# Rotary half-swap by ScalarE block copies, two tiles at a time, in a float32 transformer block pair

## The chip, the core and the metric

The kernel runs on one core of a Trainium2 chip. The metric is the device time of one execution in microseconds (us), from the first to the last instruction and what lies around it; the number quoted for a kernel is the median of its runs. The engines named below are TensorE (PE, with its weight loads PEld), VectorE (DVE), ScalarE (ACT), GpSimd (POOL) and SyncE (SP, which issues the transfers). They run at the same time, each in the order of its own program, and meet only at semaphores.

## The reference

Two transformer blocks of two layers each, on 256 tokens of width 1024, all in float32. The change touches the first block only, in its input stage: an input projection `u = h @ w_in`, of which some columns are queries and keys with heads of 64, and those are rotated by their position:

```python
def apply_rope(x, positions):
    half = HEAD_DIM // 2                      # 32
    ...
    x1, x2 = xf[..., :half], xf[..., half:]
    return jnp.concatenate([x1 * cos - x2 * sin, x2 * cos + x1 * sin], axis=-1).astype(x.dtype)

def hybrid_layer(x, ...):
    u = rms_norm(x, attn_pre_gain) @ w_in
    qa, ka = apply_rope(qa), apply_rope(ka)           # 8 query heads, 2 key heads
    qb_rot = apply_rope(qb)                           # 8 query heads, kept unrotated as well
    kc, vc = compress(kcb, ...), compress(vcb, ...)   # windows of keys and values through a small MLP
    ks, kw = apply_rope(ksb), apply_rope(kwb)         # 2 + 2 key heads
    ...                                               # attention, output, then a convolutional FFN
```

The rotation needs, for each head, its two halves of 32 exchanged: rotated = x * cos + swapped(x) * sin, with the sign in the sin table.

## The kernel before

Values are held transposed: features on the 128 partitions, the 256 tokens along the free dimension. A tile is 128 output features (two heads of 64) by 256 tokens. The input stage of layer L has 13 such tiles, numbered from `t0`; 11 of them are rotated (`ROPE`, line 177): 0 to 3 are the queries of branch A, 4 and 5 the keys KA and KS, 6 to 9 the queries of branch B, 12 the keys KW. Tiles 10 and 11 feed the compression.

Weights come in chunks, most of 1 MB, two tiles each. SP loads a chunk into one of three `raw` slots. ACT copies it to `whi` (line 609) and DVE subtracts to `wlo` (line 959), so that a float32 product is made of three passes in a reduced format; these two steps are called a split below, and `split_to(c)` does all the splits up to chunk c. There are four split slots, and a chunk's slot is free once PE has summed the chunk four before. PE multiplies a tile (lines 1537 and 1540) into a PSUM bank whose two halves ACT and DVE then bring together: ACT copies the second half to `low` (`low_copy`, line 616), DVE adds the two into `U1` (`tile_sum`, line 967). A tile's bank, one of four, is free when `tile_out` has counted the tile four before.

In the first block each engine runs through steps c = 0 to 12 (lines 711, 1134, 1725), about one chunk a step, with splits three chunks ahead: in chunk numbers of a layer, 0 to 5 are tiles 0 to 11, 6 and 7 the value projections, 8 is tile 12, then come early gate tiles 0 (chunk 9), the first compression weights (10), early gate tiles 1 (11), the second compression weights (12) and early gate tiles 2 and 3. In layer 0 the splits of steps 0 to 3 stand behind that step's tile sums (`early`), elsewhere ahead of them.

Rotary work of tile t belongs to step `rope_step(t)`, 1 to 5 for the first ten tiles and 9 for tile 12. PE multiplies the tile by a 128 x 128 permutation (`swap`, i to i xor 32) into bank 6 or 7 (line 1755). POOL makes `cq` = tile * cos (line 1440). DVE makes `tm` = bank * sin (line 1109) and adds `cq` and `tm` into the tile's place or, for tiles 6 to 9, into `QR` (line 1112). `cq` and `tm` have two buffers of one tile. Three of the keys are then also copied by ACT with their two heads exchanged (`KSW`, lines 745 and 746), KA and KS in step 3, KW in step 9.

Compression follows in the same stage: DVE builds the inputs in steps 6 and 7 (`cmp_build`, line 1123), ACT copies them to `RH` (line 718), DVE makes their low half (`cmp_lo`, line 1131), and PE multiplies them (line 1704) in between the matmuls of early gate tiles 0 and 1. Before the second compression product PE waits until the sum of early gate tile 0's second half has freed its bank (line 1700).

Of the kernel before, what the change touches and what calls it, by code (L numbers as in the profile page):

```python
# [15 lines left out]
P = 128  # L16
# [26 lines left out]

CONST = {"ident": 128, "swap": 128, "ntri": 128, "stick": 128, "mask_a": 256, "mask_c": 256,
         "mask_cmp": 32, "count": 32, "width": 2, "freq": 1, "sign": 1, "fold": 2 * N_CMP, "heads": 8}
# [7 lines left out]
def host_constants():  # L53

    c = np.zeros((P, CONST_COLS), np.float32)

    def put(name, a):
        at, w = CONST_AT[name]
        c[:, at:at + w] = np.asarray(a, np.float32).reshape(P, w)
    i = np.arange(P)  # L60
    put("ident", np.eye(P))
    put("swap", (i[:, None] == (i ^ 32)[None, :]))
    put("ntri", np.where(i[:, None] >= i[None, :], -1.0, 0.0))
    put("stick", np.where(i[:, None] < i[None, :], 0.0, NEG))
    tri = np.where(i[None, :] <= i[:, None], 0.0, NEG)
    put("mask_a", np.concatenate([np.where(i[None, :] > i[:, None], 0.0, NEG), tri], 1))
    put("mask_c", np.concatenate([np.zeros((P, P)), tri], 1))
    end = np.arange(16) * 16 + 31
    end[15] = 1 << 20
    t = np.stack([i, i + P], 1)  # L70
    put("mask_cmp", np.where(end[None, None, :] <= t[:, :, None], 0.0, NEG))
    width = np.where(i[:, None] < 64, [[2, 8]], [[4, 16]])
    put("count", 1.0 / np.minimum(np.arange(1, 17)[None, None, :], width[:, :, None]))
    put("width", 1.0 / width)
    put("freq", np.float32(10000.0) ** (-(i % 32).astype(np.float32) / np.float32(32)))
    put("sign", np.where(i % 64 < 32, -1.0, 1.0))
    put("fold", (i[:, None] < 4 * N_CMP) & (i[:, None] % (2 * N_CMP) == np.arange(2 * N_CMP)[None, :]))
    put("heads", i[:, None] // 16 == np.arange(8)[None, :])
    return c
# [96 lines left out]
PLACE = [QA, QA + 1, QA + 2, QA + 3, KA, KS, QB, QB + 1, QB + 2, QB + 3, KCB, VCB, KW]  # L176
ROPE = [0, 1, 2, 3, 4, 5, 6, 7, 8, 9, 12]
KEYS = [(4, KA), (5, KS), (12, KW)]


def rope_step(t):
    return 9 if t == 12 else t // 2 + 1

# [8 lines left out]
def build(nc, a, out):  # L192
# [98 lines left out]
    def C(name):  # L291
        at, n = CONST_AT[name]
        return const[:, at:at + n]
# [5 lines left out]
    def sem(name):  # L299
        return ctx.enter_context(nc.semaphore(name))  # L300
# [16 lines left out]
    gates_ready = sem("gates_ready")  # L317
    swap_ready, swap_used = sem("swap_ready"), sem("swap_used")
    cosmul_ready, rope_done, kswap_done = sem("cosmul_ready"), sem("rope_done"), sem("kswap_done")
# [267 lines left out]
    def _(act):  # L587
# [121 lines left out]
        for L, p in enumerate(PLAN.one):  # L709
            n0, t0, c0 = 2 * L, p["in"][0][1], p["in"][0][0]  # L710
            for c in range(13):
                early = L == 0 and c < 4
                if not early and c not in (10, 12):
                    split_to(c0 + c + 3)
                if c in (7, 8):
                    n = c - 7
                    act.wait_ge(cmp_in, 2 * L + n + 1)
                    f(RH[:, n, :, 0:30], PB[:, n, 0:480].rearrange("p (k c) -> p k c", c=30), ACT.Copy).then_inc(cmp_hi, 1)
# [18 lines left out]
                if c == 4:  # L737
# [3 lines left out]
                    ins.then_inc(cur_ready, 1)  # L741
                for n, (t, place) in enumerate(KEYS):
                    if rope_step(t) == c:
                        act.wait_ge(rope_done, 11 * L + ROPE.index(t) + 1)
                        f(KSW[HD:P, n, :], U1[0:HD, place, :], ACT.Copy)
                        f(KSW[0:HD, n, :], U1[HD:P, place, :], ACT.Copy).then_inc(kswap_done, 1)
# [15 lines left out]
            act.wait_ge(cmp_kv, L + 1)  # L762
            act.wait_ge(rope_done, 11 * L + len(ROPE))
            for e in range(2):
# [182 lines left out]
    def _(dve):  # L947
# [153 lines left out]
        for L, p in enumerate(PLAN.one):  # L1101
            n0, t0, c0 = 2 * L, p["in"][0][1], p["in"][0][0]

            def rope(r):

                t = ROPE[r]
                dst = U1[:, PLACE[t], :] if t < 6 or t > 9 else QR[:, t - 6, :]
                dve.wait_ge(swap_ready, 11 * L + r + 1)
                v.tensor_tensor(tm[:, r % 2, :], bank[6 + r % 2][:, 0:S], sinT[:, :], ALU.mult).then_inc(swap_used, 1)
                dve.wait_ge(swap_used, 11 * L + r + 1)  # L1110
                dve.wait_ge(cosmul_ready, 11 * L + r + 1)
                v.tensor_tensor(dst, cq[:, r % 2, :], tm[:, r % 2, :], ALU.add).then_inc(rope_done, 1)

# [20 lines left out]
            for c in range(13):  # L1134
# [20 lines left out]
                if c == 2 and L == 0:  # L1155
                    parameters()
                for r, t in enumerate(ROPE):
                    if rope_step(t) == c:
                        rope(r)
# [7 lines left out]
            dve.wait_ge(cmp_kv_out, L + 1)  # L1167
            dve.wait_ge(rope_done, 11 * L + len(ROPE))
            v.tensor_tensor(VC[:, :, :], bank[6][:, P:P + HD].unsqueeze(1).broadcast_to([P, 8, HD]),
# [219 lines left out]
    def _(pool):  # L1389
# [39 lines left out]
        for L, p in enumerate(PLAN.one):  # L1429
# [5 lines left out]
            g_.memset(PC[:, :, :, N_CMP:], 0.0).then_inc(pad_clear, 1)  # L1435
            for r, t in enumerate(ROPE):
                pool.wait_ge(tile_out, t0 + t + 1)
                if r >= 2:
                    pool.wait_ge(rope_done, 11 * L + r - 1)
                g_.tensor_tensor(cq[:, r % 2, :], U1[:, PLACE[t], :], cosT[:, :], ALU.mult).then_inc(cosmul_ready, 1)  # L1440
            gate = gates[:, :, :].rearrange("p b (h n) -> p (b h) n", n=3)
# [78 lines left out]
    def _(pe):  # L1520
# [166 lines left out]
        for L, p in enumerate(PLAN.one):  # L1687
# [23 lines left out]
            def fold(n):  # L1711

                pe.wait_ge(tile_out, p["cmp"][n][1] + 1)
                if n == 0:
                    pe.wait_ge(swap_used, 11 * L + len(ROPE))
                mm(bank[7 - n][:, S:S + 2 * N_CMP], HE[:, n, :], C("fold"), start=True, stop=True, **g32).then_inc(cmp_fold, 1)
# [8 lines left out]
            for c in range(10):  # L1725
# [17 lines left out]
                if c == 2 and L == 0:  # L1743
# [4 lines left out]
                    ins.then_inc(rows_t, 1)  # L1748
                for t in ROPE:
                    if rope_step(t) == c:  # L1750
                        r = ROPE.index(t)
                        pe.wait_ge(tile_out, t0 + t + 1)
                        if r >= 2:
                            pe.wait_ge(swap_used, 11 * L + r - 1)
                        mm(bank[6 + r % 2][:, 0:S], C("swap"), U1[:, PLACE[t], :], start=True, stop=True, **g32)\
                            .then_inc(swap_ready, 1)
            for m in range(2):
# [8 lines left out]
            pe.wait_ge(cur_ready, L + 1)  # L1766
            pe.wait_ge(swap_used, 11 * L + len(ROPE))
            pe.wait_ge(pad_clear, 2 * L + 2)
# [5 lines left out]
            def cmp_scores():  # L1774
# [7 lines left out]
                ins.then_inc(cmp_z, 1)  # L1782
            pe.wait_ge(rope_done, 11 * L + len(ROPE))
            pe.wait_ge(kswap_done, 3 * L + 3)
# [218 lines left out]
```

## Time and profile before

| | |
|---|---|
| time, median of 3 runs | 1698.63 us (1698.59 to 1698.97) |
| span of the profiled execution | 1697.7 us |
| PE busy | 1681.8 us, 99% |
| DVE busy | 1217.0 us, 72% |
| ACT busy | 1030.9 us, 61% |
| POOL busy | 694.6 us, 41% |
| granted TensorE clock, mean | 1.000 |

Busy shares are means over stages with different limits, and busy PE is not PE at its peak, as matmuls are pipelined and their ends modelled. So the views that matter are those of a stretch: how busy each engine is in it, in what order its instructions run, and the chain of waits, which is followed back from the last instruction to whatever released each step. In the rows a line such as L1755 is a line of the kernel; the line of a helper stands for all that call it.

### The profile page before, as it was taken

How to read it: one execution, taken by the hardware profiler on the slowest of the kernel's cores; microseconds unless marked ns; L12 is line 12 of the kernel's file. 1: busy time of each engine (PE TensorE's matmuls, PEld its weight loads, DVE VectorE, ACT ScalarE, POOL GpSimd, SP SyncE). 2: the span in 40 equal slices, each digit the busy share in tenths (PEclk: the TensorE clock that was granted, in tenths of full speed). 3: DMA queues.
4: the chain of work that ended last, by engine and by line, in shares of the span. 5: the costliest groups of instructions: out<-in, count | busy, mean ns of one | idle time of the engine just before them, and what ended most of it. 6: DMA issues, size and time to landing. Idle time of an engine off the chain costs nothing.

```text
span 1697.7 us, 26081 instructions
## 1 busy us (share of the span) xinstructions
PE 1681.8 (99%) x9714; PEld 1441.0 (85%) x9714; DVE 1217.0 (72%) x1832; ACT 1030.9 (61%) x1933; POOL 694.6 (41%) x672
## 2 busy tenths in 40 slices
PE   8999999999999999999999999999999999999998
PEld 7868888889868988889888978888898888788887
DVE  7977799958868799957664757665576647576663
ACT  5687666645786766655553657554565536575543
POOL 4154166602046176506660052673066600517640
PEclk9999999999999999999999999999999999999999
DMA  8925486576807676649656636866496665357662
GB/s 242 240 72 159 135 234 192 174 223 174 208 20 207 162 204 185 214 146 248 188 185 223 202 96 155 227 177 217 142 244 182 190 227 190 108 143 218 186 211 75
DMA packets 416352, 306.70 MB, mean 181 GB/s; under 512 B 10179, under 2 KB 369013, under 8 KB 416226
## 3 DMA queue, kind: packets, MB, share of 16 engines
q1 hardware_dynamic: 415536, 304.51, 61.7%
q8 instruction: 77, 1.26, 0.3%
q0 software_dynamic: 688, 0.53, 0.1%
q14 instruction: 49, 0.40, 0.1%
q10 hardware_dynamic: 2, 0.00, 0.0%
HBM read 303.95 MB, written 1.05 MB: 180 GB/s over the span
## 4 chain that ended last, share of the span: by engine, by line
PE 92%; DVE 4%; ACT 1%; DMA 1%; POOL 1%; issue 1%; SPq 0%; DVEq 0%; POOLq 0%
PE bank L1537 33%; PE bank L1540 16%; PE bank L1651 9%; PE bank L1652 9%; PE bank L1653 9%; PE bank L1603 3%; PE bank L1614 3%; PE bank L1611 3%; DVE whl L959 1%; DMA raw<-in_w_in 1%; PE bank L1584 1%; PE bank L1855 1%; PE bank L1825 1%; DVE PB L1215 1%; PE bank L1573 1%; PE bank L1575 1%
## 5 line engine op out<-in xcount | busy, mean ns | idle before, releaser
L959 DVE TENSOR_TENSOR whl<-raw,whl 128x1024 fp32r<-128x1024 f32 (+2 forms) x572 | 738.8, 1315 | 171.7 <-ACT whl L593 167.1
L1537 PE MATMUL bank<-hsA,whl 128*128 128x512 f32 x2384 | 762.9, 397 | 0.7 <-DVE U L969 0.6
L593 ACT ACTIVATE whl<-raw 128x1024 fp32r<-128x1024 f32 (+2 forms) x572 | 575.4, 1029 | 161.6 <-PE bank L1653 103.9
L1540 PEld LDWEIGHTS bank<-hsA,whl 128*128 128x128 f32 x2384 | 447.9, 188 | 101.4
L1540 PE MATMUL bank<-hsA,whl 128*128 128x256 f32 x2384 | 473.0, 278 | 0.0
L1537 PEld LDWEIGHTS bank<-hsA,whl 128*128 128x128 f32 x2384 | 369.3, 189 | 6.0 <-issue 3.2
L593 ACT ACTIVATE low<-bank 128x256 f32<-128x256 f32 x390 | 145.6, 379 | 274.9 <-PE bank L1537 255.3
L1402 POOL TENSOR_TENSOR HB<-CB,UB 128x256 f32<-128x256 f32 x88 | 123.7, 1405 | 337.9 <-ACT CB L596 337.2
L1651 PE MATMUL bank<-whl,hid 128*128 128x512 f32 x528 | 205.9, 390 | 0.0
L1653 PE MATMUL bank<-whl,hid 128*128 128x512 f32 x528 | 205.4, 389 | 0.0
L1652 PE MATMUL bank<-whl,hid 128*128 128x512 f32 x528 | 205.4, 389 | 0.0
L967 DVE TENSOR_TENSOR UB<-bank,low 128x256 f32<-128x256 f32 x264 | 108.8, 416 | 111.3 <-ACT low L593 111.2
L1403 POOL TENSOR_TENSOR hid<-CB,UB 128x256 fp32r<-128x256 f32 x88 | 145.0, 1648 | 0.0
L1402 POOL TENSOR_TENSOR HB<-CB 128x256 f32<-128x256 f32 x44 | 63.2, 1436 | 139.0 <-ACT CB L596 139.0
L1653 PEld LDWEIGHTS bank<-whl,hid 128*128 128x128 f32 x528 | 99.1, 188 | 20.6
L1652 PEld LDWEIGHTS bank<-whl,hid 128*128 128x128 f32 x528 | 99.1, 188 | 20.4
L1651 PEld LDWEIGHTS bank<-whl,hid 128*128 128x128 f32 x528 | 99.1, 188 | 20.3
L1298 DVE SCALAR_TENSOR_TENSOR CB<-UB,convT,CB 128x256 f32<-128x256 f32 x176 | 114.0, 706 | 0.0
L1404 POOL TENSOR_TENSOR hid<-HB,hid 128x256 fp32r<-128x256 f32 x132 | 109.6, 830 | 10.3
L1614 PE MATMUL bank<-hsA,whl 128*128 128x256 f32 x448 | 92.7, 285 | 0.5 <-DVE whl L959 0.5
L1611 PE MATMUL bank<-hsA,whl 128*128 128x256 f32 x448 | 90.5, 283 | 0.0
L1478 POOL MEMSET CU<- 128x4 f32 x2 | 0.2, 103 | 192.1 <-DVE U L967 192.1
(227 smaller groups left out, 2033.1 us busy)
## 6 DMA issues: line engine op xcount, KB each, us to landing
raw<-in_ffn_w_up SPq DMA_DIRECT2D x176, 512.0 KB, 5.3
raw<-in_ffn_w_down SPq DMA_DIRECT2D x120, 512.0 KB, 4.6
raw<-in_w_in SPq DMA_DIRECT2D x96, 512.0 KB, 6.3
raw<-in_ffn_w_gate SPq DMA_DIRECT2D x88, 512.0 KB, 4.1
raw<-in_w_out SPq DMA_DIRECT2D x32, 512.0 KB, 4.7
raw<-in_ffn_w_down SPq DMA_DIRECT2D x24, 256.0 KB, 3.0
G<-in_norm_g SPq DMA_DIRECT2D x12, 512.0 KB, 8.1
raw<-in_cmp_w SPq DMA_DIRECT2D x8, 512.0 KB, 5.9
```

The costliest lines, as they stand in the source:

```text
L593: return nc.scalar.activation(out_, in_, func, **kw)
L959: v.tensor_tensor(wlo[c_ % RING][:, x:y], raw[:, c_ % RAW, x:y], whi[c_ % RING][:, x:y].bitcast(F32), ALU.subtract)\
L1298: ins = v.scalar_tensor_tensor(y[:, n, :], UB[:, j % 2, n, k:S + k], convT[:, k, at:at + 1], y[:, n, :], ALU.mult, ALU.add)
L1402: g_.tensor_tensor(HB[:, j % 2, :], x, y, ALU.mult)
L1403: seq.link(g_.tensor_tensor(dst[:, 0:S], x, y, ALU.mult))
L1537: return mm(out_[:, 0:2 * n], whi[slot][:, at:at + P], rhs[:, 0:2 * n], start=x == 0, stop=False, **g32)
L1540: return mm(out_[:, n:2 * n], wlo[slot][:, at:at + P], rhs[:, 0:n], start=False, stop=False, **g32)
L1611: return mm(out_, whi[c % RING][:, at(m, k):at(m, k) + P], both(k, 1), start=False, stop=j == 0 and k == KD - 1, **g32)
L1614: return mm(tile_bank(t + m)[:, S:2 * S], wlo[c % RING][:, at(m, k):at(m, k) + P], hsA[:, k, 0:S], start=False, stop=j > 0 and k == KD - 1 ...
L1651: mm(y, hi, whi[s][:, x * HALF:x * HALF + HALF], start=k == k_first, stop=False, **g32)
L1652: mm(y, lo, whi[s][:, x * HALF:x * HALF + HALF], start=False, stop=False, **g32)
L1653: ins = mm(y, hi, wlo[s][:, x * HALF:x * HALF + HALF], start=False, stop=k == k_end, **g32)
```

## The change

The permutation matmuls and the `swap` constant go. The rotated tiles are taken in pairs, `ROPE` becomes five pairs and a single tile, with `tm` and `cq` now one buffer of two tiles each. ACT makes the exchanged halves by four copies of 32 partitions (the pair's 2 x 256 columns in one copy) from `U1` into `tm`, in the step after the pair's sums, behind that step's split and ahead of its low copies; it waits until the previous pair's rope is done. DVE multiplies `tm` by sin in place and adds `cq`, once for a pair, POOL multiplies by cos once for a pair. PE's waits on the swap banks go too.

```diff
-CONST = {"ident": 128, "swap": 128, "ntri": 128, ...
+CONST = {"ident": 128, "ntri": 128, ...
-ROPE = [0, 1, 2, 3, 4, 5, 6, 7, 8, 9, 12]
-KEYS = [(4, KA), (5, KS), (12, KW)]
-def rope_step(t):
-    return 9 if t == 12 else t // 2 + 1
+ROPE = [(0, 1), (2, 3), (4, 5), (6, 7), (8, 9), (12,)]
+KEYS = [(2, KA), (2, KS), (5, KW)]
+def rope_step(r):
+    return 9 if r == 5 else r + 1
...
 ACT:
+            def swapped(r, place, n):
+                act.wait_ge(tile_out, t0 + ROPE[r][-1] + 1)
+                if r:
+                    act.wait_ge(rope_done, len(ROPE) * L + r)
+                for x in range(0, P, 32):
+                    ins = f(tm[x:x + 32, 0:n, :], U1[x ^ 32:(x ^ 32) + 32, place:place + n, :], ACT.Copy)
+                ins.then_inc(swap_ready, 1)
             for c in range(13):
                 early = L == 0 and c < 4
                 if not early and c not in (10, 12):
                     split_to(c0 + c + 3)
+                for r, pair in enumerate(ROPE):
+                    if rope_step(r) == c:
+                        swapped(r, PLACE[pair[0]], len(pair))
...
-                for n, (t, place) in enumerate(KEYS):
-                    if rope_step(t) == c:
-                        act.wait_ge(rope_done, 11 * L + ROPE.index(t) + 1)
+                for n, (r, place) in enumerate(KEYS):
+                    if rope_step(r) == c:
+                        act.wait_ge(rope_done, len(ROPE) * L + r + 1)
...
 DVE, rope(r):
-                t = ROPE[r]
-                dst = U1[:, PLACE[t], :] if t < 6 or t > 9 else QR[:, t - 6, :]
-                dve.wait_ge(swap_ready, 11 * L + r + 1)
-                v.tensor_tensor(tm[:, r % 2, :], bank[6 + r % 2][:, 0:S], sinT[:, :], ALU.mult).then_inc(swap_used, 1)
-                dve.wait_ge(swap_used, 11 * L + r + 1)
-                dve.wait_ge(cosmul_ready, 11 * L + r + 1)
-                v.tensor_tensor(dst, cq[:, r % 2, :], tm[:, r % 2, :], ALU.add).then_inc(rope_done, 1)
+                t, n = ROPE[r][0], len(ROPE[r])
+                dst = U1[:, PLACE[t]:PLACE[t] + n, :] if t < 6 or t > 9 else QR[:, t - 6:t - 6 + n, :]
+                dve.wait_ge(swap_ready, len(ROPE) * L + r + 1)
+                seq.link(v.tensor_tensor(tm[:, 0:n, :], tm[:, 0:n, :], sinT[:, :].unsqueeze(1).broadcast_to([P, n, S]), ALU.mult))
+                dve.wait_ge(cosmul_ready, len(ROPE) * L + r + 1)
+                v.tensor_tensor(dst, cq[:, 0:n, :], tm[:, 0:n, :], ALU.add).then_inc(rope_done, 1)
...
 POOL:
-            for r, t in enumerate(ROPE):
-                pool.wait_ge(tile_out, t0 + t + 1)
-                if r >= 2:
-                    pool.wait_ge(rope_done, 11 * L + r - 1)
-                g_.tensor_tensor(cq[:, r % 2, :], U1[:, PLACE[t], :], cosT[:, :], ALU.mult).then_inc(cosmul_ready, 1)
+            for r, pair in enumerate(ROPE):
+                t, n = pair[0], len(pair)
+                pool.wait_ge(tile_out, t0 + pair[-1] + 1)
+                if r:
+                    pool.wait_ge(rope_done, len(ROPE) * L + r)
+                g_.tensor_tensor(cq[:, 0:n, :], U1[:, PLACE[t]:PLACE[t] + n, :], cosT[:, :].unsqueeze(1).broadcast_to([P, n, S]),
+                                 ALU.mult).then_inc(cosmul_ready, 1)
...
 PE:
-                for t in ROPE:
-                    if rope_step(t) == c:
-                        r = ROPE.index(t)
-                        pe.wait_ge(tile_out, t0 + t + 1)
-                        if r >= 2:
-                            pe.wait_ge(swap_used, 11 * L + r - 1)
-                        mm(bank[6 + r % 2][:, 0:S], C("swap"), U1[:, PLACE[t], :], start=True, stop=True, **g32)\
-                            .then_inc(swap_ready, 1)
```

## Rows read from the trace of the kernel before

**Rows 1.** Engines over the span: busy us, share, instructions

```profile
PE 1681.8 (99%) x9714; PEld 1441.0 (85%) x9714; DVE 1217.0 (72%) x1832; ACT 1030.9 (61%) x1933; POOL 694.6 (41%) x672
```

**Rows 2.** Stretches: length, then PE, PEld, DVE, ACT, POOL busy; clock, DMA, GB/s

```profile
25.90:69.20 43.30, 43.30 (x248) 39.13 (x247) 41.74 (x73) 24.25 (x42) 13.78 (x19) 1.00 0.86 228
399.00:426.00 27.00, 26.70 (x157) 23.40 (x156) 24.37 (x41) 14.96 (x28) 7.69 (x8) 1.00 0.87 241
```

**Rows 3.** Chain of waits, layer 0: start us, length us, what

```profile
44.88 3.18 DVE whl L959 x3
...
66.47 0.85 ACT V L593 x2
...
72.69 0.76 issue
```

**Rows 4.** Chain of waits, layer 1, pieces around the swap matmuls

```profile
402.92 0.45 PE bank L1755 x2
...
404.76 0.67 PE bank L1755 x2
...
411.01 0.86 PE bank L1755 x4
...
444.02 0.43 PE bank L1755 x2
...
444.88 0.36 PE bank L1704
```

**Rows 5.** ACT groups by shape: count, then busy, mean ns, idle before

```profile
L593 ACT ACTIVATE whl<-raw 128x512 fp32r<-128x512 f32 x28 | 16.9, 626 | 16.1 <-PE bank L1653 13.0 <-DMA raw<-in_ffn_w_down 3.1
...
L593 ACT ACTIVATE H<-H,ns 128x512 f32<-128x512 f32 x18 | 13.0, 724 | 0.6
...
L593 ACT ACTIVATE KSW<-U 64x256 f32<-64x256 f32 x12 | 5.0, 416 | 10.2 <-DVE U L1112 10.2
```

**Rows 6.** ACT in order of time: start us, length, what [idle before <-releaser]

```profile
45.78 1.66 ACT L593 ACTIVATE whl<-raw 128x816 fp32r<-128x816 f32 x2
...
401.18 0.64 ACT L593 ACTIVATE low<-bank 128x256 f32<-128x256 f32 x2
...
414.73 0.84 ACT L593 ACTIVATE KSW<-U 64x256 f32<-64x256 f32 x2 [3.30 <-DVE U L1112]
...
419.14 1.15 ACT L593 ACTIVATE whl<-raw 128x512 fp32r<-128x512 f32 x2
...
423.94 0.38 ACT L593 ACTIVATE low<-bank 128x256 f32<-128x256 f32 x1 [2.40 <-PE bank L1537]
...
439.73 2.02 ACT L593 ACTIVATE whl<-raw 128x1024 fp32r<-128x1024 f32 x2
```

**Rows 7.** DVE: product group, rope lines (ns min/median/max), splits of layer 0

```profile
L1004 DVE TENSOR_TENSOR H<-X,G 128x512 f32<-128x512 f32 x18 | 12.3, 684 | 0.0
...
L1109 DVE TENSOR_TENSOR tm<-bank,sinT x22: 407/416/425, 29.6 to 444.7; 128x256 f32<-128x256 f32 x22
...
L1112 DVE TENSOR_TENSOR U<-cq,tm x14: 425/606/877, 30.7 to 445.1; 128x256 f32<-128x256 f32 x14
...
44.81 4.29 DVE L959 TENSOR_TENSOR whl<-raw,whl 128x816 fp32r<-128x816 f32 x4
```

**Rows 8.** POOL in order of time, two cosine products of layer 0

```profile
43.87 0.74 POOL L1440 TENSOR_TENSOR cq<-U,cosT 128x256 f32<-128x256 f32 x1 [2.68 <-DVE U L1112]
45.03 1.37 POOL L1440 TENSOR_TENSOR cq<-U,cosT 128x256 f32<-128x256 f32 x1 [0.42 <-DVE U L1112]
```

**Rows 9.** PE in order of time, first compression product of layer 1

```profile
436.72 0.28 PE L1704 MATMUL bank<-whl,RHP 128*128 128x256 f32 x1
```

**Rows 10.** DVE in order of time: compression low halves, a gate tile's sum

```profile
62.80 0.66 DVE L1131 TENSOR_TENSOR RHP<-PB,RHP 128x480 fp32r<-128x480 f32 x1
...
433.44 0.65 DVE L1131 TENSOR_TENSOR RHP<-PB,RHP 128x480 fp32r<-128x480 f32 x1
...
444.35 0.43 DVE L967 TENSOR_TENSOR SGE<-bank,low 128x256 f32<-128x256 f32 x1 [0.66 <-ACT low L593]
```

## What the change will do to the time

> **What bounds the kernel now.** I read the engine shares first: TensorE (PE) is busy 99% of the span [rows 1]. Read alone, this says that matmuls taken away are time won. But the rotary work lies only in the two input stages, so I read the stretches next. In the first layer's (25.9 to 69.2 us) VectorE (DVE) is busy 41.74 of 43.30 us, hardly less than PE, ScalarE (ACT) 24.25. In the second's (399 to 426 us) DVE has 24.37 of 27.00 us, ACT 14.96 [rows 2]. The reader is to see two engines that are full at once. Which of them sets the time is told by the chain of waits, read third. In the first layer it runs through DVE's splits, sums and rope, with an ACT piece at 66.47, until 72.69, where PE takes it over [rows 3]: no swap matmul before that point is on it. In the second layer it runs through PE and its swap matmuls: 2.5 us for the first two pairs (402.92 to 405.43), 0.86 for each of three pairs, 0.43 for the single one [rows 4].
>
> **What the change removes, adds and moves.** *PE.* 22 swap matmuls go, 11 a layer. By the chain, the second layer can give back 2.5 + 3 x 0.86 + 0.43 = 5.5 us, the first nothing of its own [rows 3, 4].
>
> *ACT.* Each pair needs four copies of 32 x 512, the last tile four of 32 x 256. The nearest rows: a 64 x 256 copy between partition halves is 416 ns, and two of them took 0.84, so without overlap; a 128 x 512 copy is 626 ns [rows 5, 6]. So a pair is 4 x 0.626 = 2.5 us, the single one 4 x 0.416 = 1.7, 14.2 a layer and 28.4 in all. Bounds for a pair: 2.2 if copies overlap as two 128 x 512 splits do (1.15 together, so 0.53 for each beyond the first), 2.9 at the costliest 512-wide copy, 724 ns [rows 5, 6]. I take 2.5, since the row without overlap is the one that shifts partitions. No row shows a copy on 32 partitions.
>
> *DVE.* Two multiplies and two adds of 256 columns a pair, 2 x 0.416 + 2 x 0.606 = 2.04 us at their medians, become one of each on 512. A 512-wide product of two SBUF inputs is 684 ns, so 1.4 us: 0.6 less [rows 7]. *GpSimd (POOL).* Two 256-wide products become one of twice the width, with one buffer, so it starts only when the previous pair's rope is done. It takes 2 x 0.74 = 1.5 us alone; beside DVE a 256-wide one took 1.37, and DVE's adds went from 425 to as much as 877 ns, 0.45 more [rows 7, 8]. For one of twice the width I count 0.9 us of stretch on DVE's next split (bounds 0.4 and 1.5), about 0.4 more than the present products put on that split.
>
> *The new waits.* In each step ACT's order becomes: split of the chunk three ahead, wait for the previous pair's rope (one buffer), four copies, then the two low copies. Behind that wait stand the low copies that DVE needs for its tile sums, and the next split. DVE in turn waits in its rope for the swap. The two hand the work to and fro in order.
>
> **The second layer, step by step.** (a) The chunk-4 split ends at 401.2, and the low copies 2 and 3 stood right behind it at 401.18 for 0.64 [rows 6]. Now pair 0 goes first: they end at 401.2 + 2.5 + 0.6 = 404.3. (b) From there one turn of ACT is split 2.0, copies 2.5, low copies 0.6, some 5.2 with the wait for rope. PE's chunk without its swap is 5.6 (405.43 to 411.01 [rows 4]). So ACT keeps pace but wins back next to nothing: 409.4, 414.7. (c) Step 3 also holds the KSW copies. They wait for the rope of the same step (3.30 us of idle now [rows 6], 2.2 by my sum: sum, multiply, add) and take 1.7: the lows of step 4 end near 423, those of step 5 near 428.0. Now the last ends at 423.94 + 0.38 = 424.3 [rows 6]. Hence 3.7 us late. (d) Behind it DVE works serially (rope, split, compression input, split, its low half) to 433.44 + 0.65 = 434.1 [rows 10], and all of it moves by about 3.6. PE, 2.5 us ahead by then and waiting for no swap, stands at the first compression product (436.72 now [rows 9]) until some 437.75: +1.05. (e) The split of the second compression chunk, at 439.73 for 2.02 now [rows 6], moves by the same 3.7, to end at 445.4. Then ACT has the single swap, 1.7, before the low copies of early tile 0, 0.65, and DVE sums the second of them in 0.4. That sum, at 444.35 for 0.43 now, frees PE's product of 444.88 [rows 4, 10]. It comes at 445.4 + 1.7 + 0.65 + 0.4 = 448.2 or a little later, 3.5 us behind. So in this layer not -5.5 but **+3.5 us**.
>
> **The first layer.** DVE is the chain already. Splits follow the low copies here until step 3, so DVE has a split of 2.4 us, 3.3 with the stretch, between two ropes, and ACT's copies fit beside it: 3.3 + 0.7 (sums) + 1.4 is about today's pace. From the KSW step on it loses. ACT leaves KSW near 46.5 (split 7 began at 45.78 [rows 6]); split 1.6, copies 2.5, lows 0.65 bring the sums of step 4 to 51.0, where they stood at 44.81 + 4.29 = 49.1 [rows 7]; the rope's saving leaves 1.4 us late, and step 5 loses another 1.0. The first compression input's low half is done at 65.9 against 62.80 + 0.66 = 63.5 [rows 10]. PE's release at 72.69 + 0.76 = 73.45 [rows 3], the sums of early tile 0, again stands behind the single swap and moves to 76.2: **+2.75 us**. What follows hangs on PE, so I let both delays stay.
>
> The sum is 3.5 + 2.75 = 6.25 us on a span of 1697.7, which lies 0.9 under the median of 1698.63; the median becomes **1704.9**. Its bounds: copies at 2.2 take 0.3 from five turns a layer, and the low stretch about 1 us a layer: +2 in all; copies at 2.9 add 0.4 x 5 a layer: +10.
>
> **A rule against the change.** DVE's multiply now finds the swapped values in SBUF; today it reads them from PSUM and is never over 425 ns in 22 instances, while the adds, with two SBUF inputs, reach 877 [rows 7]. The Trainium skill (SBUF — State Buffer, Who interferes with whom) says why: a VectorE instruction with two SBUF inputs contends with a GpSimd instruction that reads SBUF, and whichever issues first makes the other wait for its whole length. The stretch in the rows (0.45 beside a product of 0.74) is less than that, so by that rule the time is a rival, not the forecast.
>
> **The rivals.** (A) *The gain arrives, faster.* If ACT, idle for 12 to 19 us in these stretches [rows 2], does the copies in its gaps and DVE wins 0.6 a pair, the second layer gives 5.5 and the first 5 x 0.6 = 3.0: 1690.1. ACT's idle share speaks for it; against it, that idle time lies behind waits for tile ends and transfers, while the copies stand ahead of the low copies. It decides whether the last low copies of step 5 end less than 2.6 us later than now: that is the slack with which the first compression input reaches PE in the second layer (434.1 against 436.72 [rows 9, 10]). (B) *A wash.* Copies overlap at 2.2 us and the stretch is 0.4: the lags shrink to about 1 us a layer: +2, 1700.6. (C) *The shared read port.* Each 512-wide product holds DVE for 1.5 in place of 0.9 us, 5 x 0.6 = 3 a layer; the first layer pays it all, the second, where DVE waits for ACT anyway, a third: +4 more, 1709. (D) *PE's clock.* PE would stand 4 to 5 us at each first compression product. The granted clock is 1.00 in both stretches [rows 2], the level of 2.4 GHz; if the stand let it fall to 1.2, early tile 0 (436.72 to 444.02, 7.3 us [rows 4, 9]) would take 7 us more, 3 of them covered by the next wait: +4 a layer, 1713.
>
> **How the numbers follow.** Forecast 0.42, A 0.15, B 0.25, C 0.13, D 0.05. About 0.2% (3.4 us) is what a measurement of this kernel can tell from no change. A is faster, B the same, forecast, C and D slower: 0.15, 0.25, 0.60. The range takes in B, the forecast and C, from 1696 to 1710, and leaves A and D out (0.20).
>
> **What would show it.** Right: four copies of 0.6 us a pair; DVE idle before tile sums until ACT's low copies, in both stages; PE idle of 3 to 5 us before the first compression products and some 2 before the second; all later work shifted by the same 6 us. Wrong: no PE idle at the compression products (then A), copies at another price (B), DVE's 512-wide operations stretched far beyond 1 us (C), a granted clock under 1.00 just behind the first compression products (D). The weakest step is (c): how KSW, split and copies queue on ACT is worked out from durations.

## The result, and the profile after

The changed kernel takes 1705.68 us (median of 5 runs, 1705.21 to 1706.34), the kernel before 1698.9 beside it. The ratio is 1.0041 with a 95% interval of [1.0029, 1.0054]: slower by 6.8 us, where the forecast of 1704.9 was 6.3 over its median. The rows below are from an execution of 1705.21 us with a span of 1703.4.

The engine shares of after, which answer to [rows 1], come first: 44 matmul records fewer on PE (two for each of the 22), 48 copies and 28.1 us more on ACT.

```profile
PE 1677.7 (98%) x9670; PEld 1436.9 (84%) x9670; DVE 1216.7 (71%) x1812; ACT 1059.0 (62%) x1981; POOL 693.1 (41%) x662
```

The stretches of after, with the columns of [rows 2], and under them two short ones behind the first compression product of each layer:

```profile
25.90:69.20 43.30, 37.46 (x203) 33.12 (x202) 39.35 (x61) 34.24 (x57) 12.84 (x14) 0.93 0.83 215
399.00:426.00 27.00, 24.98 (x152) 22.40 (x152) 20.50 (x24) 21.38 (x35) 7.55 (x4) 0.94 0.81 232
...
66.00:68.00 2.00, 2.00 (x7) 1.81 (x8) 1.96 (x7) 0.00 (x0) 0.00 (x0) 0.50 0.79 90
...
442.00:444.00 2.00, 2.00 (x10) 1.76 (x9) 1.94 (x7) 0.37 (x1) 0.00 (x0) 0.61 0.84 177
```

In both stages PE and DVE are now less busy than in [rows 2], and ACT has 10.0 and 6.4 us more. Three engines wait for each other where two were full. The last two rows show the granted clock at 0.50 and 0.61, where it was 1.00 before.

ACT in order of time, layer 1 (start, length, what, idle before and who ended it), to be laid beside [rows 6]:

```profile
404.17 2.55 ACT L592 ACTIVATE tm<-U 32x512 f32<-32x512 f32 x4
406.74 0.66 ACT L592 ACTIVATE low<-bank 128x256 f32<-128x256 f32 x2
...
419.78 1.71 ACT L592 ACTIVATE KSW<-U 64x256 f32<-64x256 f32 x4 [1.88 <-DVE U L1123]
421.52 1.66 ACT L592 ACTIVATE whl<-raw 128x816 fp32r<-128x816 f32 x2
423.21 2.56 ACT L592 ACTIVATE tm<-U 32x512 f32<-32x512 f32 x4
425.79 0.66 ACT L592 ACTIVATE low<-bank 128x256 f32<-128x256 f32 x2
...
430.96 0.66 ACT L592 ACTIVATE low<-bank 128x256 f32<-128x256 f32 x2
```

The pair of low copies stands right behind four block copies each time; before it stood right behind a split. DVE of the same stretch shows who pays, in its idle times: 1.75 and 1.84 us before tile sums for the low copies, 2.69 before a split for ACT's split behind the key copies.

```profile
407.15 0.76 DVE L979 TENSOR_TENSOR U<-bank,low 128x256 f32<-128x256 f32 x2 [1.75 <-ACT low L592]
...
422.44 1.93 DVE L971 TENSOR_TENSOR whl<-raw,whl 128x816 fp32r<-128x816 f32 x2 [2.69 <-ACT whl L592]
426.21 0.76 DVE L979 TENSOR_TENSOR U<-bank,low 128x256 f32<-128x256 f32 x2 [1.84 <-ACT low L592]
...
440.50 0.65 DVE L1142 TENSOR_TENSOR RHP<-PB,RHP 128x480 fp32r<-128x480 f32 x1
```

And PE, which answers to [rows 9] and to the last row of [rows 4]: it stands before the first compression product of each layer and again before the second.

```profile
65.96 0.55 PE L1717 MATMUL bank<-whl,RHP 128*128 128x256 f32 x1 [4.95 <-DVE RHP L1142]
...
76.31 0.36 PE L1717 MATMUL bank<-whl,RHP 128*128 128x256 f32 x1 [0.60 <-issue]
...
441.41 0.36 PE L1717 MATMUL bank<-whl,RHP 128*128 128x256 f32 x1 [3.03 <-DVE RHP L1142]
...
451.76 0.36 PE L1717 MATMUL bank<-whl,RHP 128*128 128x256 f32 x1 [1.06 <-issue]
```

In the chain of waits (start, length, what), block copies now stand in the stretches where [rows 3] had mostly DVE and [rows 4] the swap matmuls:

```profile
47.82 0.63 ACT tm L592
...
428.38 0.63 ACT tm L592
```

The second compression product of layer 1 started at 444.88 before [rows 4] and starts at 451.76 now, 6.9 us later. That is the whole loss: ScalarE's table loads are still 6.9 us late at 912 us. (The spans of the two profiled executions differ by 5.7 only. Against this execution of before, after, e2, e5 and e9 below all win 1.0 to 1.2 us in the second block, which no edit touches, so this difference is not the change's.)

### The profile page after: what moved, and what is told of

It reads as the page before. It is cut to its first block, busy times and chain, and to the rows that moved or that the text cites. A ratio compares the mean times of both kernels' runs of the same rounds, so it can differ in the third digit from the quotient of the medians.

```text
span 1703.4 us, 25982 instructions
## 1 busy us (share of the span) xinstructions
PE 1677.7 (98%) x9670; PEld 1436.9 (84%) x9670; DVE 1216.7 (71%) x1812; ACT 1059.0 (62%) x1981; POOL 693.1 (41%) x662
## 4 chain that ended last, share of the span: by engine, by line
PE 90%; DVE 5%; ACT 3%; issue 1%; DMA 1%; SPq 1%; DVEq 0%; ACTq 0%
PE bank L1550 32%; PE bank L1553 16%; PE bank L1664 9%; PE bank L1665 9%; PE bank L1666 9%; PE bank L1616 3%; PE bank L1627 3%; PE bank L1624 3%; DVE whl L971 1%; PE bank L1597 1%; PE bank L1857 1%; DMA raw<-in_w_in 1%; PE bank L1827 1%; ACT tm L592 1%; DVE PB L1226 1%
```

## The experiments

The theory is the prediction's: ACT works in order, the copies stand ahead of the low copies and of the next split, and so DVE's sums, its chain to the compression inputs and PE's compression products come late (the *order theory*). Its rivals are that ACT simply has too much to do, that the single buffers make the engines wait in turn, that VectorE's and GpSimd's wider operations collide, and that PE's clock costs the time.

The table has for each kernel the time against the runs of before on the same chip, then from its profiled execution when DVE has made the low half of the first compression input in each layer, and when PE starts the second compression product of layer 1 (all in us from the span's start; the start of the first stage itself scatters by up to 1.4 us between executions, so that differences of the table's last three columns are good to about that).

| kernel | median | ratio to before | low half, layer 0 | low half, layer 1 | 2nd product, layer 1 |
|---|---|---|---|---|---|
| before | 1698.7 to 1699.1 | 1 | 63.46 | 434.09 | 444.88 |
| after | 1705.68 | 1.0041 [1.0029, 1.0054] | 65.70 | 441.15 | 451.76 |
| e1 no copies | 1697.45 | 0.9991 [0.9983, 1.0] | 63.88 | 434.00 | 443.99 |
| e2 copies behind the lows | 1703.80 | 1.0025 [1.0014, 1.0035] | 64.19 | 439.12 | 449.10 |
| e3 two buffers | 1704.73 | 1.0035 [1.0023, 1.0047] | 66.07 | 440.70 | 451.30 |
| e4 pairs, exchange by PE | 1698.01 | 0.9994 [0.9985, 1.0003] | 63.55 | 434.24 | 444.49 |
| e5 before, unread copies ahead | 1706.14 | 1.0044 [1.0032, 1.0057] | 66.01 | 441.37 | 452.04 |
| e5b before, unread copies behind | 1700.84 | 1.0013 [1.0004, 1.0022] | 64.10 | 436.40 | 446.38 |
| e7 rope a step later | 1704.71 | 1.0035 [1.0022, 1.0047] | 64.69 | 438.80 | 449.61 |
| e8 unread products, first place | 1707.98 | 1.0055 [1.0042, 1.0068] | 65.86 | 443.86 | 454.55 |
| e9 unread products in the stand | 1706.51 | 1.0047 [1.0034, 1.0059] | 65.76 | 442.43 | 453.04 |
| e10 both: behind, and products | 1702.86 | 1.0022 [1.0012, 1.0032] | 64.39 | 438.72 | 448.70 |
| e13 PE's exchange, two cosine buffers | 1696.82 | 0.9989 [0.998, 0.9998] | 61.27 | 432.49 | 443.44 |
| e14 copies off the chain | 1696.77 | 0.9988 [0.9979, 0.9997] | 61.60 | 431.95 | 441.92 |

The last column is the key to all the others: against before it moves by -3.0 to +9.7 us, and in each of the 13 changed kernels the time moves by the same amount within 1.2 us.

### Without the copies (e1)

```diff
-                for r, pair in enumerate(ROPE):          # ACT
-                    if rope_step(r) == c:
-                        swapped(r, PLACE[pair[0]], len(pair))
...
-    dve.wait_ge(swap_ready, len(ROPE) * L + r + 1)       # DVE
-    ...tensor_tensor(tm[:, 0:n, :], tm[:, 0:n, :], sin..., ALU.mult)
+    dve.wait_ge(tile_out, t0 + ROPE[r][-1] + 1)
+    ...                                              # and a wait for its own previous add
+    ...tensor_tensor(tm[:, 0:n, :], U1[:, PLACE[t]:PLACE[t] + n, :], sin..., ALU.mult)
```

> The kernel after without ScalarE's copies: VectorE multiplies the tile itself, its halves not exchanged, by sin and adds the cosine product, so this leaves out the exchange of halves and nothing else; pairs, 512-wide operations and single buffers stay. Order theory (the copies stand ahead of the low copies in ScalarE's in-order queue, and that alone is the loss): both what PE saved and what VectorE saved arrive, 1690 to 1693 us. Wide-operation theory (the loss is VectorE's 512-wide rope beside POOL's 512-wide product): the loss mostly stays, 1700 us or more. Single-buffer theory (the loss is POOL and VectorE waiting for the previous pair): above 1698. If the order theory holds, PE's idle before both first compression products falls under 2 us.

Measured 1697.45. The copies are the loss: 8.2 us go with them. But only 1.3 us of the hoped 6 to 9 are left as a gain, with an interval that reaches 1, so the order theory's number was wrong on that side; PE's idle before the first product fell under 2 us in layer 1 only (2.59 in layer 0). PE shows why, in layer 1:

```profile
434.26 0.35 PE L1716 MATMUL bank<-whl,RHP 128*128 128x256 f32 x1 [1.57 <-DVE RHP L1141]
...
443.99 0.36 PE L1716 MATMUL bank<-whl,RHP 128*128 128x256 f32 x1 [1.97 <-DVE whl L968]
```

It reaches the first product 2.5 us earlier than in [rows 9], stands 1.57 there, and stands 1.97 at the second. The profile names DVE's split of the second compression chunk for the latter; DVE's sums behind it end at 443.88, and they are what frees the bank. ACT starts its part of that split hardly sooner than in [rows 6]:

```profile
439.60 2.02 ACT L592 ACTIVATE whl<-raw 128x1024 fp32r<-128x1024 f32 x2
```

### Behind the low copies (e2), two buffers (e3), and pairs with PE's exchange (e4)

```diff
 e2: the loop over swapped() moved from ahead of the low copies to behind them
 e3: the pairs alternate between two buffers
-                if r:
-                    act.wait_ge(rope_done, len(ROPE) * L + r)
+                if r >= 2:
+                    act.wait_ge(rope_done, len(ROPE) * L + r - 1)
+                tm = PT[:, r % 2, :].rearrange("p (n t) -> p n t", n=2)
 e4: no copies; on PE, two matmuls a pair into the halves of one bank, which DVE multiplies by sin
+    for x, t in enumerate(pair):
+        ins = mm(bank[6 + r % 2][:, x * S:x * S + S], C("swap"), U1[:, PLACE[t], :], ...)
```

> The kernel after with the same copies moved behind the two low copies of the same step, ahead of the key copies. Order theory: VectorE's tile sums are no longer late, most of the loss goes: 1699 to 1701 us, and VectorE's idle before the tile sums falls from 0.8 to 1.8 us a step to under 0.5. Amount theory (28 us more of ScalarE's work are too much wherever they stand): 1704 to 1706. What could spoil it: VectorE's rope of the same step now waits for the copies, 2.5 us behind the lows, and this wait takes the place of the other; then 1703 to 1706 with the idle time before the multiply in place of that before the sums.

> The kernel after with two buffers for the exchanged pairs, so that ScalarE waits for the rope two pairs back and not for the previous one; the order of its queue is not changed. Order theory: ScalarE's waits for the rope ahead of its copies are 0.3 to 1.3 us in five places, but the low copies still stand behind 2.5 us of copies: 1703 to 1705.5 us. Handshake theory (the single buffer makes ScalarE and VectorE take turns, and that is the loss): 1699 to 1700.

> Pairs, 512-wide sin and cos products and single buffers as in the kernel after, but the exchange is made by PE's permutation matmuls as before, two into one bank of 512 columns. Order theory: without copies ahead of the low copies there is no loss, and VectorE keeps its saving of 0.6 us a pair: 1696 to 1699 us. Wide-operation theory (VectorE's rope and POOL's products twice as wide collide): over 1700, with VectorE's split beside the products at 3.4 us as in the kernel after and the sums late behind it. PE's saving is given up here, so against the run without copies it tells what the 22 matmuls are worth where nothing else is late: 0 to 5.5 us.

e2 gave 1703.80: the spoiled case of the expectation, in which one wait takes the place of the other. Its DVE shows it in layer 0, where it stands before the multiply, for the copies.

```profile
50.51 0.69 DVE L1121 TENSOR_TENSOR tm<-tm,sinT 128x512 f32<-128x512 f32 x1 [1.15 <-ACT tm L592]
```

e3 gave 1704.73, about 1 us under after with intervals that overlap: the single buffer is not the loss. e4 gave 1698.01, not to be told from before: pairs and wide operations cost nothing that shows in the time, though DVE's split beside GpSimd's wide product is as long in e4 as in after (3.45 us). The 0.6 us a pair that DVE should save hardly showed either: the first low half comes at 63.55 in e4 and 63.88 in e1, 63.46 before. PE's 22 matmuls are worth 0.6 us beside e1, not told from none.

### The place in the queue alone (e5, e5b)

```diff
 the kernel before, with this in ACT's step c: e5 ahead of the low copies, e5b behind them
+    for r, pair in enumerate(pairs):
+        if (9 if r == 5 else r + 1) == c:
+            act.wait_ge(tile_out, t0 + pair[-1] + 1)
+            for x in range(0, P, 32):
+                f(tm_[x:x + 32, 0:n, :], X[x ^ 32:(x ^ 32) + 32, 0:n, 0:S], ACT.Copy)
```

> The kernel before (PE still makes the exchange) with four unused ScalarE copies of 32 partitions a pair added where the change puts them, ahead of the step's low copies; they copy another buffer to a place nobody reads. So ScalarE has the change's work at the change's place, without its waits on the rope and without anybody waiting for it. Order theory: the low copies stand 2.5 us late behind them, +3 to +5 us over before, 1701.5 to 1704. Handshake theory (the loss lies in the waits between ScalarE and VectorE): 1698.5 to 1699.5.

> The same unused copies behind the step's two low copies, ahead of the key copies. Order theory: the low copies no longer stand behind them; +0 to +1.5 us, 1698.7 to 1700.2. Amount theory (ScalarE is too full for 28 us more wherever they stand, as its next split stands behind them): the same as with the copies ahead, +3 to +5.

e5 gave 1706.14, e5b 1700.84. Copies that nobody reads, in a kernel that still makes the exchange on PE, cost 7.3 us ahead of the low copies and 2.0 behind them: 5.3 us are the place alone. The other 2.0 are what they cost behind the low copies, where ACT's next split still stands behind them, so this pair of runs does not tell amount from place there. The low half of the first compression input of layer 1, e5's row first, then e5b's, is 7.3 and 2.3 us later than the 433.44 in [rows 10]:

```profile
440.72 0.65 DVE L1143 TENSOR_TENSOR RHP<-PB,RHP 128x480 fp32r<-128x480 f32 x1
```

```profile
435.75 0.65 DVE L1143 TENSOR_TENSOR RHP<-PB,RHP 128x480 fp32r<-128x480 f32 x1
```

Both costs were larger than expected, the sign and the order as the order theory had them. After is about as slow as e5, though PE has 22 matmuls fewer there; after also has the waits for the rope, which e5 lacks, so this fits with little gain from PE but does not show it alone.

### The rope a step later (e7)

```diff
 on top of e2 and e3
+def lag_step(r):
+    return 9 if r == 5 else r + 2
...
-                    if rope_step(r) == c:        # DVE's rope, ACT's key copies
+                    if lag_step(r) == c:
```

> The kernel after with the copies behind the low copies, two buffers for the exchanged pairs, and VectorE's rope of each pair one step later (pairs 0 to 4 in steps 2 to 6; the key copies of KA and KS with it), so that no engine waits for the exchange in the step in which it is made. The single tile is left where it is. Handshake theory (what stays with the copies behind the low copies, 5 us over before, is VectorE standing before its multiply until the copies are done): 1699 to 1701. Amount theory (ScalarE's 5.2 us a turn and 1.7 of key copies are all that it has beside PE's 5.6 a chunk): 1702 to 1704.

1704.71: no better than e2, and in the range of neither theory. No engine waits for the exchange of a pair now (DVE still does for the single tile, 1.3 us a layer), but two other things do wait, here in layer 0, ACT first and then DVE:

```profile
48.51 1.71 ACT L596 ACTIVATE KSW<-U 64x256 f32<-64x256 f32 x4 [2.16 <-DVE U L1129]
```

```profile
50.91 1.29 DVE L976 TENSOR_TENSOR whl<-raw,whl 128x512 fp32r<-128x512 f32 x2 [2.44 <-ACT whl L596]
...
55.64 2.36 DVE L976 TENSOR_TENSOR whl<-raw,whl 128x1024 fp32r<-128x1024 f32 x2 [1.44 <-ACT whl L596]
```

The key copies, which have to wait for the rope, stand ahead of ACT's next split, and DVE waits 2.44 us for that; it waits 1.44 for the one that stands behind the block copies. Behind these the last pair's rope, 1.4 us, now stands ahead of the compression input. All are the same fault as in the change: something that can wait, ahead of something that DVE needs.

### PE's clock (e8, e9, e10)

```diff
 e8: behind the wait for the first compression chunk; e9 and, on top of e2, e10: ahead of it
+    if n == 0:
+        for y in range((11, 6)[L]):          # e9 (19, 11), e10 (16, 13)
+            mm(bank[6][:, :], whi[p["early"][0][0] % RING][:, 0:P], hsA[:, 0, :], ...)
```

> The kernel after, with products that nobody reads (11 of 512 columns in the first layer, 6 in the second) put where PE stands before the first compression product, 4.4 and 2.4 us of work in stands of 5.0 and 3.0, so that the granted clock does not fall there. Clock theory (the rows of after show 0.50 for 6 us behind the stand in the first layer, 0.54 to 0.61 for 4 us in the second; that costs several us): 1698 to 1701. Cover theory (PE's slow tile ends within 0.6 and 1.1 us of the sum that it has to wait for anyway, which ScalarE and VectorE make late): no gain, 1704 to 1706, with the wait before the second compression product grown to 3 us or more.

> The kernel after with 19 and 11 products of 512 columns that nobody reads, of about 0.24 us each, now put ahead of PE's wait for the first compression chunk, so that they run inside the stands of 5.0 and 3.0 us (4.5 and 2.6 us of work) and the granted clock stays at 1.00 behind them. Clock theory: 1699 to 1702 us. Cover theory (the sum for which the second compression product waits is made late by ScalarE and VectorE, and PE only reaches it earlier): 1704.5 to 1706, with 3 us or more of wait at the second compression products in place of 0.6 and 1.1.

> The copies behind the low copies, and 16 and 13 such unread products in PE's stands before the first compression product. With the copies behind the lows, ScalarE waits for PE's slow tile: 2.40 us before the second low copy of early tile 0 in the first layer and 1.10 in the second, at a granted clock of 0.50 to 0.75. Clock theory: these waits go and the sum comes 1.5 and 0.6 us sooner, 1701 to 1702.5 against 1703.8 without the products. If the clock costs nothing here either: 1703 to 1704.5.

e8 missed its aim: PE's stand is first a wait for the chunk itself, so the unread products began behind it and at the low clock, and made PE late (1707.98).

```profile
65.34 5.06 PE L1716 MATMUL bank<-hsA,whl 128*128 128x512 f32 x11 [4.14 <-DVE whl L971]
```

e9 put them into the stand. The stretch from 66 to 68 us, 0.50 in after, has clock 1.00, and PE then stands 2.6 us at both second products where it stood 0.60 and 1.06:

```profile
76.40 0.55 PE L1720 MATMUL bank<-whl,RHP 128*128 128x256 f32 x1 [2.62 <-issue]
...
453.04 0.36 PE L1720 MATMUL bank<-whl,RHP 128*128 128x256 f32 x1 [2.61 <-issue]
```

```profile
66.00:68.00 2.00, 1.98 (x13) 1.82 (x14) 1.96 (x8) 0.00 (x0) 0.00 (x0) 1.00 0.72 83
...
76.00:78.00 2.00, 1.60 (x5) 1.47 (x6) 1.05 (x3) 0.87 (x3) 0.00 (x0) 0.50 0.86 221
...
454.00:456.00 2.00, 2.00 (x15) 1.82 (x14) 0.39 (x2) 1.96 (x5) 0.00 (x0) 1.00 1.04 351
```

The second product of layer 0 starts at 76.40 against 76.31 in after, whose stage begins at the same time: the cover theory's result. So in after the clock fell, and cost nothing. e5 says the same: its clock is 1.00 behind both first products, and it loses as much.

The time of e9 was 1706.51, no gain, and 0.5 over the cover theory's range. The rows show why: the fall of the clock only moved to the new stand (0.50 from 76 to 78 us), and there nothing waits behind it. The fifth matmul of that product, in after and in e9:

```profile
78.27 0.29 PE L1717 MATMUL bank<-whl,RHP 128*128 128x256 f32 x1
```

```profile
79.68 0.29 PE L1720 MATMUL bank<-whl,RHP 128*128 128x256 f32 x1
```

It is 1.4 us later, and all of layer 1 runs 1.3 us later than in after, with no fall of the clock of its own. So in these runs the slow clock costs what it slows, unless PE would have waited anyway.

e10 was to show a place where it does cost, as ACT waited 2.40 us for PE's slow tile in e2. It gave 1702.86 against 1703.80, with ranges that overlap (1700.76 to 1703.85 and 1701.0 to 1704.97). In the time this stays open, but the rows of layer 0 show both sides, the first and the eighth matmul of the second product, in e2 and in e10:

```profile
75.42 0.36 PE L1717 MATMUL bank<-whl,RHP 128*128 128x256 f32 x1 [0.51 <-issue]
...
78.78 0.28 PE L1717 MATMUL bank<-whl,RHP 128*128 128x256 f32 x1
```

```profile
74.36 0.36 PE L1720 MATMUL bank<-whl,RHP 128*128 128x256 f32 x1 [1.97 <-DVE whl L971]
...
79.25 0.28 PE L1720 MATMUL bank<-whl,RHP 128*128 128x256 f32 x1
```

Without the slow tile the product starts 1.06 us sooner, so there the clock did cost; but PE stood 1.97 us before it, the clock was 0.50 from 76 to 78 us, and the eighth matmul comes 0.47 us later than in e2.

### Two kernels that are faster (e13, e14)

```diff
 e13, on top of e4: two buffers for the pair's cosine product, key copies of KA and KS in step 4
-                if r:
-                    pool.wait_ge(rope_done, len(ROPE) * L + r)
+                if r >= 2:
+                    pool.wait_ge(rope_done, len(ROPE) * L + r - 1)
-                    if rope_step(r) == c:
+                    if rope_step(r) + (r == 2) == c:
 e14, on top of e7: two buffers for the cosine product too, and
-    return 9 if r == 5 else r + 2
+    return 9 if r > 3 else r + 2
-                    if lag_step(r) == c:             # ACT's key copies
+                    if (6 if r == 2 else 9) == c:
```

> A try at a better kernel: the exchange by PE into one bank a pair, VectorE's sin product and add in pairs as in the kernel after, but two buffers for the pair's cosine product, so that GpSimd waits for the rope two pairs back, and the key copies of KA and KS one step later, behind the next step's low copies, so that ScalarE's next split does not stand behind them. The run with PE's exchange in pairs gave 1698.0. If GpSimd's single buffer and ScalarE's wait before the key copies (3.3 us before) hold VectorE's chain: 1694 to 1697. If PE's own work is the bound there: 1697.5 to 1698.5.

> ScalarE keeps the exchange, but nothing on VectorE's chain waits for it: the copies stand behind the low copies, two buffers for the exchanged pairs and two for the cosine products, VectorE's rope of pairs 0 to 3 one step later and that of pair 4 in step 9 behind the sums of early gate tile 0, the key copies of KA and KS in step 6, where ScalarE stood 3.3 us. If position and waits are the whole loss, VectorE's first compression low half comes near 61 us in the first layer (65.05 in the kernel after, 62.80 before) and PE, without its 22 matmuls, can take some of their 5.5 us: 1693 to 1697 us, below both kernels. If ScalarE's amount is the bound (5.2 us a turn beside PE's 5.6 a chunk): 1698 to 1702, with ScalarE's splits ahead of VectorE's in the chain of waits.

Both beat before, by 2.0 and 2.3 us, with intervals that just leave 1 out, and both lie in the range of their first theory. e14 has the changed kernel's copies, all 48 at the same price, and PE without its matmuls; what differs from after is what stands ahead of what, and the second buffers. Its first low halves:

```profile
60.95 0.65 DVE L1149 TENSOR_TENSOR RHP<-PB,RHP 128x480 fp32r<-128x480 f32 x1
...
431.30 0.65 DVE L1149 TENSOR_TENSOR RHP<-PB,RHP 128x480 fp32r<-128x480 f32 x1
```

They come 4.1 and 9.2 us before those of after. So in this order ScalarE's amount is not the bound, and the copies' price alone did not make the loss, but what stood behind them, and behind the waits, in the queues. That the copies cost nothing at all in e14 isn't shown: its second cosine buffers and later key copies, which e13 has too, may cover some of it. Which of e14's edits counts most wasn't tried one by one, nor the two of e13. And PE, even here, gives back little:

```profile
441.92 0.36 PE L1724 MATMUL bank<-whl,RHP 128*128 128x256 f32 x1 [1.96 <-DVE whl L977]
```

It stands 1.96 us at the second product of layer 1. e13, whose PE still makes the exchange, is as fast as e14 within their intervals.

## Why the prediction was right, point by point

*The price of the copies* was right: 2.55 us a pair and 1.70 for the single tile, where 2.5 and 1.7 were forecast, 28.5 in all (25.2 + 3.3) for 28.4. Rival B's overlap didn't come.

```profile
L592 ACT ACTIVATE tm<-U 32x512 f32<-32x512 f32 x40 | 25.2, 630 | 3.9 <-DVE U L1123 2.5 <-DVE QR L1123 0.9
L592 ACT ACTIVATE tm<-U 32x256 f32<-32x256 f32 x8 | 3.3, 416 | 0.1
```

*Layer 1, steps (a) to (e).* The stage starts 2.9 us later in after (its chunk-4 split ends at 404.14, 401.2 before), which is taken off here. (a) The lows end at 404.5, forecast 404.3. (b) A turn is 5.25 us, forecast 5.2. (c) The lows of steps 4 and 5 end at 423.5 and 428.7, forecast near 423 and 428.0: 4.4 late in place of 3.7. This was called the weakest step, and it is the mis-sized one. The key copies waited 1.88 us where 2.2 was summed, but the copies of step 5 then waited for the rope another 0.46, which the sum didn't have. (d) The first compression product starts at 438.5, forecast 437.75. (e) The second starts at 448.9, forecast 448.2: +4.0 in place of +3.5.

*Layer 0.* This execution's stage starts 0.4 us earlier than before's (ACT's first split at 24.36 against 24.79), which is added here. KSW is left at 46.5, as forecast; the sums of step 4 start at 51.2, forecast 51.0 (the terms of that sum make 51.25); the first low half is done at 66.1, forecast 65.9; the second product starts at 76.7, forecast 76.2: +3.3 in place of +2.75. With layer 1's 4.0 the two make 7.3, the medians 6.8; the 0.5 between them is within the scatter of the stage's start.

*The stretch on DVE* was forecast at 0.9 us a split and is 1.1: the 1024-wide splits beside POOL's product take 3.45, against 2.35 alone:

```profile
38.91 3.45 DVE L971 TENSOR_TENSOR whl<-raw,whl 128x1024 fp32r<-128x1024 f32 x2
...
57.98 2.35 DVE L971 TENSOR_TENSOR whl<-raw,whl 128x1024 fp32r<-128x1024 f32 x2
```

By the Trainium skill's rule (SBUF — State Buffer, Who interferes with whom) it would be up to the product's whole length, 1.30 us where nothing slows it; the trace has most of it. Rival C counted 1.5 and was too high by more than the forecast was too low.

*PE's clock.* Rival D had 0.05, and its condition came true: the granted clock fell to 0.50 and 0.61 behind the stands of 4.95 and 3.03 us, which the forecast had at 3 to 5. Its price was wrong. The clock stayed low for some 4 us only: from its first to its last matmul the first compression product took 9.1 and 8.7 us in place of 7.0 in both layers before, not 7 us more. And PE's slow tile ended 0.60 and 1.06 us before the sum that it has to wait for; e9 shows that a fast one ends 2.6 before and starts nothing sooner. That is also why the "some 2" us of idle before the second products came out at only 0.60 and 1.06.

*The wrong step* is the first one, on PE: that the second layer "can give back" 5.5 us because its chain of waits runs through the swap matmuls. Rival A rested on it with 8.5 us. e1, with no copies at all, gains 1.3. The rows of before had told it. PE's second product, at 444.88 [rows 4], needs the sum that DVE ends at 444.35 + 0.43 = 444.78 [rows 10]. ACT's low copy for that sum waited for PE's own tile, but DVE had only just left its split:

```profile
440.83 2.52 DVE L959 TENSOR_TENSOR whl<-raw,whl 128x1024 fp32r<-128x1024 f32 x2 [0.52 <-ACT whl L593]
443.28 0.41 DVE L967 TENSOR_TENSOR SGE<-bank,low 128x256 f32<-128x256 f32 x1
```

```profile
443.94 0.38 ACT L593 ACTIVATE low<-bank 128x256 f32<-128x256 f32 x1 [1.92 <-PE bank L1537]
```

DVE stood 0.66 us before this sum [rows 10], behind a split that waits for ACT's and not for PE. However early PE comes, the sum can move forward only by these 0.66 and by what DVE itself gains. In e1 the sum ends 0.9 us sooner, straight behind the other one, and PE stands 1.97 for it. The chain of waits names what ended last, not by how much. The forecast escaped this only because the sum of ACT's and DVE's delays was carried to that very point, where PE's gain no longer counted.

*The order theory* is right, but the place of the copies is not all of it: 5.3 of the 7.3 us in e5 and e5b. Moving them behind the low copies gave 1.7 of 6.8 (e2, 5.1 over its before), as DVE then waited for them and for the split behind the key copies. All of it went only when nothing that DVE needs next stood behind something that waits or isn't needed yet (e14).

## What to carry to other kernels

Before work is given to an engine that is idle 44% of a stretch, list what stands behind the new work in that engine's queue and who needs it next; in e5 and e5b 5.3 of 7.3 us came with the place ahead of the low copies, and 2.0 stayed behind them. Before matmuls are taken away, look at every wait further on in the stage and note by how much it isn't on the path: here VectorE's chain was only 0.7 us short of ending last, and that swallowed most of 5.5. If the work has to move, put it behind what is urgent, double its buffers, and use its result a step later, as e14 does; e7, with only part of this, gained nothing over e2.

## What the runs showed of the hardware

A copy of 32 partitions by 512 columns takes 628 ns, as long as the 626 of 128 partitions, and one of 256 columns 416, as long as that of 64 partitions [rows 5]: fewer partitions save nothing. Four in a row take 2.55, so they don't overlap, while two 1024-wide splits of 1.06 take 2.02 together.

PE's clock after a stand can't be told from the stand's length alone in these runs: it fell to 0.50 behind 2.62 us in layer 0 of e9 and stayed at 1.00 behind 2.61 us in layer 1, in the rows above.

VectorE's split and GpSimd's product slowed each other when both inputs of the split were in SBUF, and VectorE's multiply with one input in PSUM was not slowed. In after, POOL's cosine product of the third pair falls on DVE's split:

```profile
44.50 1.93 POOL L1452 TENSOR_TENSOR cq<-U,cosT 128x512 f32<-128x512 f32 x1 [3.22 <-DVE U L1123]
```

```profile
44.27 4.86 DVE L971 TENSOR_TENSOR whl<-raw,whl 128x816 fp32r<-128x816 f32 x4
```

In e13 the second buffer lets the product start right behind the sums, so that it falls on the multiply that reads PE's bank, and on the add:

```profile
41.98 1.30 POOL L1445 TENSOR_TENSOR PT<-U,cosT 128x512 f32<-128x512 f32 x1 [4.50 <-DVE U L968]
```

```profile
41.82 0.68 DVE L1113 TENSOR_TENSOR tm<-bank,sinT 128x512 f32<-128x512 f32 x1
42.54 1.29 DVE L1116 TENSOR_TENSOR U<-PT,tm 128x512 f32<-128x512 f32 x1
43.76 3.75 DVE L960 TENSOR_TENSOR whl<-raw,whl 128x816 fp32r<-128x816 f32 x4
```

The product takes 1.30 in place of 1.93, the multiply its 0.68, the add, with two inputs in SBUF, 1.29 in place of 0.69, and the split 3.75 in place of 4.86. The Trainium skill (SBUF — State Buffer, Who interferes with whom) says that a VectorE instruction with at most one SBUF input, outside its two-port modes, does not contend with GpSimd, and that one with two contends with a GpSimd instruction that reads SBUF; these rows agree.
